# A two-layer decoder trunk: mixer reordered, casts moved, a pair of tap matrices and the output weights given other places and times

### Which function is being tuned?

```python
def reference(x, c, ...):
    sc = jax.nn.silu(c)
    for l in range(2):
        mod = sc @ mod_w[l] + mod_b[l]
        sh1, sc1, g1, sh2, sc2, g2 = [m[:, None, :] for m in jnp.split(mod, 6, axis=-1)]
        h = rms_norm(x, mix_pre_g[l]) * (1.0 + sc1) + sh1
        z = h @ w_in[l]                                # 1024 -> 1792
        z_a, z_b, z_c = split(z)                       # 768, 768, 256
        y_a = spatial_gating(gelu(z_a), ...)           # 128 x 128 masked, 6 heads
        y_b = conformer_conv(z_b, ...)                 # a * sigmoid(g), 31 taps, layer norm, silu
        y_c = multiscale_pool(z_c, ...)                # trailing means over 2/4/8/16 tokens
        y = concatenate([rms_norm(y_a, ga), rms_norm(y_b, gb), rms_norm(y_c, gc)])
        x = x + g1 * rms_norm(y @ w_out[l], mix_post_g[l])
        h = rms_norm(x, ffn_pre_g[l]) * (1.0 + sc2) + sh2
        u = causal_depthwise_conv(h @ ffn_up[l], ...)  # 1024 -> 5632, 3 taps
        ug, uv = split(u)
        y = (gelu(ug) * uv) @ ffn_down[l]
        x = x + g2 * rms_norm(y, ffn_post_g[l])
    return x
```

### Which lines change?

- Layer 0's 19 cast jobs are spread anew: 1, 1, 2, 2, 4, 4 in tiles 1 to 6, none in tile 7, two after the convolution's last group, three in the first feed-forward tile.
- The third pair of tap matrices lies over the gate weights (R1), zeroed after the last gate product. The output weights come in two parts: chunks 0 to 2 where the whole load was, chunks 3 to 7 after the convolution's last group; in layer 0 the two casts stand ahead of this part in the queue.
- In tiles 1 to 7, chunks 0 to 3 of `pre_scale` move from DVE to ACT. On DVE `pre_norm` and the branch scale change places. The sum of branch C uses the bank SF instead of a turn in the ring.
- In layer 1's tile 0 the squares of tile 1 come after the gate evictions, its sum on PE after the fourth gate block instead of the second, and the pooling sums ahead of the adds of squares on POOL.
- At the end of each layer's last tile the residual adds (`add_f`) are on DVE, each behind its `post_f`, and the x loads wait for them one by one. The last tile's sum of squares is formed by DVE in four parts.

```diff
+FIRST = [0, 0, 1, 2, 4, 6, 10, 14, 14]
...
+def scaled(i, c):
+    l, t = divmod(i, NT)
+    if t > 0 and c < 4:
+        return "act", 4 * (i - l - 1) + c + 1
+    return "dve", 4 * (i + l) + c + 1
...
-    TZP = [... R4b[:, 0:5120], R4b[:, 5120:10240], R2[:].bitcast(BF16)[:, 0:5120])]
+    TZP = [... R4b[:, 0:5120], R4b[:, 5120:10240], R1b[:, 3072:8192])]
...
+    def stat_bank(kind):
+        return SF if kind in ("C", "fpost") else SM
...
# PE
-                            pe.wait_ge(v_ht, 8 * i + kc + 1)
+                            eng, n = scaled(i, kc)
+                            pe.wait_ge(a_ht if eng == "act" else v_ht, n)
...
-                    if tb == (3 if i == 0 else 1) and t < NT - 1:
+                    if tb == (3 if t == 0 else 1) and t < NT - 1:
                         stat("pre", i + 1)
...
-                    pe.wait_ge(d_wout, 16 * (l + 1))
+                    pe.wait_ge(d_wout, 32 * (l + 1))
...
# ACT
+            def pre_scale(i):
+                l, t = divmod(i, NT)
+                b = x_load(1, l, t)[0]
+                act.wait_ge(v_xr, 2 * i + 1)
+                if i >= 2:
+                    act.wait_ge(*ready(("u", i - 2, 2)))
+                for c in range(4):
+                    act.activation(out=HTM[:, i % 2, c, :], in_=X[:, b, c, :], func=AF.Identity, scale=DV[:, l, c:c + 1],
+                                   bias=MOD[:, l, c:c + 1]).then_inc(a_ht, 1)
...
-                    if more:
-                        for q in range(4):
-                            pre_square(i + 1, q)
...
-                if i == 0:
-                    rstd("pre", 1)
+                if t == 0:
+                    if l > 0:
+                        for q in range(4):
+                            pre_square(i + 1, q)
+                    rstd("pre", i + 1)
...
+                if more:
+                    pre_scale(i + 1)
...
# DVE
-                for c in range(8):
+                for c in range(4 if t > 0 else 0, 8):
...
+            def add_f(i, m):
+                b = x_load(2, i // NT, i % NT)[0]
+                v.wait_ge(v_yf, 4 * i + m + 1)
+                v.tensor_tensor(out=YF[:, 2 * m:2 * m + 2, :], in0=X[:, b, 2 * m:2 * m + 2, :], in1=YF[:, 2 * m:2 * m + 2, :], op=ALU.add).then_inc(x_out, 1)
...
                     for m in range(4):
                         post_f(i - 1, m)
+                        add_f(i - 1, m)
...
-                if t < NT - 1 and i > 0:
-                    pre_norm(i + 1, 0)
                 gated(l, i, 2)
                 gated(l, i, 3)
+                if 0 < t < NT - 1:
+                    pre_norm(i + 1, 0)
...
-                if t > 0:
-                    branch_scale(l, i - 1, "C")
...
                 if t < NT - 1:
                     pre_norm(i + 1, 1)
+                if t > 0:
+                    branch_scale(l, i - 1, "C")
+                if t < NT - 1:
                     pre_scale(i + 1)
...
# POOL
             def cast_jobs(l, t, part, parts):
-                for job in JOBS[JPT * t:JPT * t + JPT][part::parts]:
+                jobs = JOBS[JPT * t:JPT * t + JPT] if l > 0 else JOBS[FIRST[t]:FIRST[t + 1]]
+                for job in jobs[part::parts]:
                     cast_job(l, job)
...
+            def pool_sums(i):
...
-                if l > 0 and t == 0:
-                    for m in range(4):
-                        add_f(i - 1, m)
+                if t == 0:
+                    pool_sums(i)
...
+                    if i == 0 and j in (0, 3, 5):
+                        cast_job(0, JOBS[16 + (0, 3, 5).index(j)])
...
-                g.wait_ge(*ready(("u", i0 + NT - 1, 2)))
-                g.memset(R2[:, 0:2560], 0.0).then_inc(g_zero, 1)
-                g.dma_start(out=WOUT, in_=wout_d[l]).then_inc(d_wout, 16)
+                g.wait_ge(*ready(("ga", i0 + NT - 1, 3, 1)))
+                g.memset(R1[:, 1536:4096], 0.0).then_inc(g_zero, 1)
+                g.dma_start(out=WOUT[:, 0:3], in_=wout_d[l, :, 0:3]).then_inc(d_wout, 16)
                 add_pairs("C", i0 + NT - 1, 0)
                 add_pairs("A", i0 + NT - 1, 0)
+                g.wait_ge(*ready(("cv", l, NG - 1)))
+                if l == 0:
+                    for job in JOBS[14:16]:
+                        cast_job(0, job)
+                g.dma_start(out=WOUT[:, 3:8], in_=wout_d[l, :, 3:8]).then_inc(d_wout, 16)
...
# SP
-                        sp.wait_ge(g_fx, 4 * i)
+                        src = source(1, l, 1)
                         for h in range(4):
-                            x_part(x_load(1, l, 1)[0], source(1, l, 1), h)
+                            sp.wait_ge(x_out, 4 * (i - 1) + h + 1)
+                            x_part(x_load(1, l, 1)[0], src, h)
```

More of the change, by code:

```diff
@@ L61, in sums @@
 def sums(kind, i):
-    return 4 if kind in ("post", "fpre") and i % NT == 0 else SUMS[kind]
+    return 4 if kind in ("post", "fpre") and i % NT == 0 or (kind, i) == ("fpost", L * NT - 1) else SUMS[kind]
 def stat_order():
@@ L87 @@
 ST = {s: n for n, s in enumerate(STATS)}
-SN = [sum(k != "C" for k, _ in STATS[:n]) for n in range(len(STATS))]
 PAIR0, SUM0, SUM_OF_PAIR, STAT_OF_SUM = {}, {}, [], []
@@ L111, in ring_order @@
                 keys += [("ga", i, b, h) for h in range(2)]
-                if b == 2 and t > 0:
-                    keys.append(("st", i - 1))
             keys += [("u", i, c) for c in range(3)]
@@ L124, in ring_order @@
             n += 1
-            if g == 7:
-                out.append((("st", l * NT + NT - 1), n % 6))
-                n += 1
         for t in range(-1, NT):
@@ L263, in build @@
     R4b = R4[:].bitcast(BF16)
-    TZP = [t.rearrange("p (s u q) -> p s u q", s=2, q=16) for t in (R4b[:, 0:5120], R4b[:, 5120:10240], R2[:].bitcast(BF16)[:, 0:5120])]
+    TZP = [t.rearrange("p (s u q) -> p s u q", s=2, q=16) for t in (R4b[:, 0:5120], R4b[:, 5120:10240], R1b[:, 3072:8192])]
     TZ = [TZP[n // 2][:, n % 2] for n in range(2 * RT)]
@@ L349, in build @@
     v_ht = sem("v_ht")
+    a_ht = sem("a_ht")
     v_yts = sem("v_yts")
@@ L378, in build @@
     x_add = sem("x_add")
-    g_fx = sem("g_fx")
+    x_out = sem("x_out")
     def ready(key):
@@ L386, in freed @@
         return fb[b], n + 1
+    def stat_bank(kind):
+        return SF if kind in ("C", "fpost") else SM
     def stat_done(n):
-        kind, i = STATS[n]
-        return ready(("st", i)) if kind == "C" else (p_st, SN[n] + 1)
+        return p_st, n + 1
     def stat_read(n):
-        kind, i = STATS[n]
-        return freed(("st", i)) if kind == "C" else (a_ln, SN[n] + 1)
+        return a_ln, n + 1
     def out_bank(key):
@@ L440, in stat @@
                 n = ST[(kind, i)]
[L441 to L447, removed]
+                out = stat_bank(kind)[:]
+                same = [s for s in range(n) if stat_bank(STATS[s][0]) is stat_bank(kind)]
+                if same:
+                    pe.wait_ge(*stat_read(same[-1]))
                 if kind == "fpost" and i < (L - 1) * NT:
@@ L453, in stat @@
                     mm = pe.matmul(out, lhsT=onesb[:], rhs=BT[:, b, :] if nb == 4 else BS[:, (b0 + b) % 3, :], start=b == 0, stop=b == nb - 1)
-                mm.then_inc(p_ring if kind == "C" else p_st, 1)
+                mm.then_inc(p_st, 1)
             def mod_group(g):
@@ L587, in mod_quarter @@
                     i = l * NT + t
-                    last = ("fpost", i - 1) if t > 0 else ("A", i + NT - 1)
+                    last = ("fpost", i - 1) if t > 0 else ("C", i + NT - 1)
                     pe.wait_ge(*stat_read(ST[last]))
@@ L715, in rstd @@
                     act.wait_ge(*rstd_used(*STATS[n - 3]))
[L716 to L721, removed]
+                act.activation(out=SS[:, n % 3, :], in_=stat_bank(kind)[:], func=AF.Ln, scale=1.0 / DIV[kind], bias=EPS).then_inc(a_ln, 1)
                 act.wait_ge(*stat_read(n))
@@ L795, in mixer_in @@
                         act.activation(out=VST[:, 4, :], in_=VST[:, 4, :], func=AF.Exp, scale=-0.5).then_inc(a_var, 1)
-                        if more and i > 0:
+                        if more and t > 0:
                             rstd("pre", i + 1)
@@ L1126, in mixer_in @@
                     sgu_bias()
-                    pre_norm(1, 0)
-                if t > 0:
-                    branch_scale(l, i - 1, "C")
+                if t == 0:
+                    pre_norm(i + 1, 0)
                 if t == 0:
@@ L1316, in ffn @@
                                                 op=ALU.add).then_inc(v_mq, 1)
+                if i == L * NT - 1:
+                    for q in range(4):
+                        add_pair("fpost", i, q)
                 if l + 1 < L and not more:
@@ L1397, in _ @@
                 post_f(L * NT - 1, m)
+                add_f(L * NT - 1, m)
         @block.gpsimd
@@ L1470, in add_f @@
                 g.wait_ge(v_yf, 4 * i + m + 1)
-                g.tensor_tensor(out=YF[:, 2 * m:2 * m + 2, :], in0=X[:, b, 2 * m:2 * m + 2, :], in1=YF[:, 2 * m:2 * m + 2, :], op=ALU.add).then_inc(g_fx, 1)
```

(29 more changed lines are left out.)

### Where does the old version spend its time?

How to read it: one execution, slowest core, us unless ns; L and a number is a source line. 1 busy time by engine, 2 the same in 40 slices (tenths; PEclk the granted TensorE clock), 3 DMA queues, 4 the chain that set the end, 5 groups by cost and what they waited for, 6 DMA issues and landing times.

```text
span 3212.5 us, 52724 instructions; the slowest of 8 cores (3184.5 to 3212.5 us)
## 1 busy us (share of the span) xinstructions
PE 2744.9 (85%) x14852; PEld 1319.2 (41%) x14852; DVE 2189.6 (68%) x3701; ACT 1877.0 (58%) x2845; POOL 1495.9 (47%) x1025
## 2 busy tenths in 40 slices
PE   3746874999999999999976888589999999999996
PEld 1423362444444444444433445334444444444432
DVE  2846845768677686866757886376868677687673
ACT  2534624675757667576535663367675766767652
POOL 2523521447465564755544552024546455464543
PEclk9979966999999999999998997689999999999998
DMA  9789465578696776856933214724545455454542
GB/s 184 135 142 151 104 144 173 135 185 216 173 226 187 209 182 194 215 168 188 237 95 124 74 43 107 217 82 153 182 155 176 162 176 177 159 182 147 172 156 100
DMA packets 170484, 512.80 MB, mean 160 GB/s; under 512 B 17680, under 2 KB 55440, under 8 KB 167696
## 3 DMA queue, kind: packets, MB, share of 16 engines
q1 hardware_dynamic: 149120, 437.81, 42.7%
q0 software_dynamic: 21088, 71.62, 15.8%
HBM read 524.36 MB, written 91.37 MB: 192 GB/s over the span
## 4 chain that ended last, share of the span: by engine, by line
PE 56%; DVE 12%; ACT 10%; issue 8%; DMA 6%; SPq 3%; POOL 3%; another core or an unknown queue 2%; DVEq 0%; ACTq 0%; POOLq 0%
PE P L628 28%; PE P L604 10%; PE P L580 6%; PE P L503 4%; DVE R L1299 2%; DMA R<-down_b 2%; ACT R L874 2%; DVE R L1093 2%; DMA R<-taps_b 1%; DVE X L1003 1%; PE P L488 1%; DMA X<-x_fm 1%; DVE R L1065 1%; PE P L515 1%
## 5 line engine op out<-in xcount | busy, mean ns | idle before, releaser
L628 PE MATMUL P<-R 128*128 128x512 bf16 x5632 | 1279.7, 382 | 87.8 <-DVE R L1302 57.8
L628 PEld LDWEIGHTS P<-R 128*128 128x128 bf16 x5632 | 544.8, 98 | 770.1 <-issue 144.3
L890 ACT ACTIVATE R<-P,PV 128x510 f32<-128x510 f32 x704 | 541.0, 775 | 522.3 <-PE P L628 483.3
L1553 POOL TENSOR_TENSOR R<-R 128x512 bf16<-128x512 f32 x352 | 452.9, 1287 | 693.5 <-ACT R L895 683.2
L604 PE MATMUL P<-R 128*128 128x512 bf16 x2816 | 623.7, 379 | 6.9 <-DMA R<-down_b 6.9
L1302 DVE SCALAR_TENSOR_TENSOR R<-P,PV,R 128x510 f32<-128x510 f32 x704 | 526.6, 748 | 75.4 <-DVE R L1299 2.7
L1299 DVE SCALAR_TENSOR_TENSOR R<-P,PV,R 128x511 f32<-128x511 f32 x704 | 527.7, 750 | 50.3 <-DVE R L1294 1.1
L1419 POOL TENSOR_TENSOR SQ<-SQ 128x1024 f32<-128x1024 f32 x120 | 298.2, 2485 | 513.3 <-ACT SQ L923 283.0
L604 PEld LDWEIGHTS P<-R 128*128 128x128 bf16 x2816 | 274.6, 98 | 338.7 <-issue 10.5
L1294 DVE SCALAR_TENSOR_TENSOR R<-P,PV,CORR 128x2 f32<-128x2 f32 x704 | 148.9, 211 | 285.8 <-ACT R L890 284.9
L580 PE MATMUL P<-R 128*128 128x512 bf16 x1024 | 243.4, 383 | 1.7 <-ACT R L820 1.7
(11 more groups left out here) (155 smaller groups left out, 3048.5 us busy)
## 6 DMA issues: line engine op xcount, KB each, us to landing
R<-up_b SPq DMA_DIRECT2D x352, 512.0 KB, 4.1
R<-down_b SPq DMA_DIRECT2D x128, 512.0 KB, 5.0
X<-x_fm SPq DMA_DIRECT2D x64, 512.0 KB, 14.1
X<-xs_s SPq DMA_DIRECT2D x64, 512.0 KB, 5.6
R<-down_b SPq DMA_DIRECT2D x64, 384.0 KB, 4.1
up_b<-up_c POOLq DMA_DIRECT2D x22, 1024.0 KB, 15.0
xs_s<-R SPq DMA_DIRECT2D x32, 512.0 KB, 11.0
out_fm<-R SPq DMA_DIRECT2D x32, 512.0 KB, 6.8
```

Source lines behind the costliest of these rows:

```text
L628: mm = pe.matmul(P[:, 2 * (j % 2) + g, :], lhsT=WU[s][:, kc, g * 128:(g + 1) * 128], rhs=HTF[:, kc, :], start=kc == 0, stop=kc == 7)
L890: act.activation(out=ACC[:, n % 3, g, 2:T], in_=P[:, 2 * (j % 2) + g, 2:T], func=AF.Identity, scale=PV[:, l, PV_FW + 88 + jj:PV_FW + 89 + ...
L1553: g.tensor_tensor(out=AT[:, j - 1, :], in0=ACC[:, k % 3, 0, :], in1=ACC[:, k % 3, 1, :], op=ALU.mult).then_inc(g_at, 1)
```

### How fast was the old version?

| | us |
|---|---|
| time, median of 3 runs | 3221.51 (3219.6 to 3488.34) |
| profiled execution's own time | 3214.01 |
| its span on the slowest core | 3212.5 |
| PE busy | 2744.9 (85%) |
| DVE busy | 2189.6 (68%) |
| ACT busy | 1877.0 (58%) |
| POOL busy | 1495.9 (47%) |

### Did it help?

The edit saved 2.7% of the run time.

The changed kernel takes 3136.78 us, the median of 4 runs (3133.57 to 3324.48), against 3221.51 before; the ratio of after to before is 0.9732, with a 95% interval of 0.9709 to 0.9756.

A forecast was written before the change was run, and what follows sets the result against it. The prediction took layer 0's mixer to stall on x loads held up by casts and modulation weights, and the mixer elsewhere to run through DVE. 45 + 18 + 14 - 6 + 7 + 3 = 81 us off 3221.5 gave 3140 us, between 3105 and 3180.

The forecast's parts named there:

- behind the convolutions: Layer 0, after the convolution: the remaining five eighths of the output weights, behind two casts, may hold the output projection; 6 us lost.
- casts leave the stalled tiles: Layer 0's mixer: casts and modulation weights hold up the x load; spreading the casts removes 45 of some 62 us.
- scale moved to ACT: Mixer tiles, chain through DVE: four pre_scale chunks a tile go to ACT, 26 us at most, 18 us taken.
- the boundary of the layers: Between the layers, x load of 10.95 us behind four GpSimd adds: earlier adds and a later sum give 7 us.
- start of the convolutions: Convolution start: the 2.24 us memset leaves the path and the 18.74 us tap transfer shrinks; 7 us a layer, 14 together.
- end of the kernel: Kernel's end: the POOL add of 2.34 us and its follower go, the adds run on DVE; 3 us gained.
- The strongest way to the other side: Casts stop x and taps in tiles 5 to 7 for 62 us; late output weights hold both projections some 20 us each; 3235 us.

### Why was the prediction right, and where it was not?

The forecast was 3140 us within 3105 to 3180; 3136.78 were measured. The main cause of the gain was named: x of the next tiles waited behind the casts of layer 0's weights. The change gives those casts other tiles, and with the old schedule put back into the changed kernel the two waits for x returned (61.6 us instead of about 12), layer 0's mixer took 353.5 us instead of 307.9, and the kernel stood at 0.9816 of before instead of 0.9732. That the total fits so closely is luck: two large errors met, 16.7 us too little lost behind the convolutions and 11.0 us too little won at the end.

| term | forecast, us | measured, us |
|---|---|---|
| casts leave the stalled tiles | -45 | -45.6 |
| scale moved to ACT, and the boundary of the layers | -18 and -7 | -27.5 together |
| start of the convolutions | -14 | -16.3 |
| behind the convolutions | +6 | +22.7 |
| end of the kernel | -3 | -14.0 |

The -45.6 are the mixer of layer 0 with the old schedule put back (353.5 us) against the changed one; the -27.5 are what is left of the two mixers' gain, 7.8 us in layer 0 and 19.7 in layer 1.

- **The stops in layer 0's mixer.** The forecast took 39.73 and 22.61 us of standing still, held that 45 would go, and that the rest would stay with the four jobs in each of tiles 5 and 6. It is 45.6 by the old schedule put back, and 42.0 by the new schedule put alone into the kernel before. Its reason, that the later tiles load no modulation weights, fits tiles 5 and 6 only: tiles 3 and 4 load them, and gave up one cast each. What the traces show is that from 125 to 184 us, around the load of x for tile 4, six casts were issued before and two after, while from 150 to 300 us it was nine in both. The part of the modulation weights themselves was not tried. What stayed is one wait of 9.4 to 14.1 us, in tile 5, which took 42.7 us beside neighbours of 35.2 and 35.7. The median landing time of a part of x fell from 43.6 to 16.8 us. From 200 to 225 us, in the first stop, PE was idle and its granted clock was 0.50, that is 1.2 GHz; the same 25 us after the change, with PE busy for 21.2 of them, show a mean of 0.86.
- **Four chunks of the scale from DVE to ACT.** 18 of at most 26 us were forecast. With them back on DVE the two mixers lost 23.3 us, so the claim that DVE bounds a mixer tile is shown. By the ratios of the whole kernels it is 17 us, about the 18. ACT, feared to give part of it back, does so to some degree: it takes 0.80 us for a chunk where DVE took 0.53, and PE waited 10.6 us for its chunks between 1700 and 1900 us.
- **The boundary.** 7 us were forecast from earlier adds and a later sum. Layer 1's tile 0 went from 61.1 to 54.5 us, 6.6 less. PE, which had waited 32.5 us for the squares' sums between 1655 and 1760 us, now waits 10.0 us for them and 11.0 for DVE's gate (1615 to 1720 us). Neither the earlier adds nor the later sum was tried alone.
- **The start of the convolutions.** 14 us were forecast, 7 a layer; 9.2 and 7.1 were measured. The wait of PE for taps in layer 0 fell from 15.9 to 6.2 us. Which part of the gain the earlier zeroing brought and which the smaller first load of output weights was argued, not tried alone.
- **Behind the convolutions: the step that was mis-sized most.** It said that the late output weights behind two casts may hold the output projection for 6 us in layer 0. Layer 0 lost 19.3 us and layer 1 lost 3.4. The output weights explain only 5.3 of it, as PE's wait, which is close to the forecast's 6; another 13.3 PE waited for an eviction of ACT, which stood behind a reload of convolution rows. The forecast missed that the same two casts share the DMA engines with the store of the last convolution rows, for which this reload waits: it took 35.6 us to land instead of 13.9, and DVE sat idle 28.3 us for the reload in layer 0 against 8.3 before. With the two casts moved on into the feed-forward block this stretch fell from 87.3 to 71.5 us, the block did not grow, and the kernel reached 0.9684 of before. That leaves 3.5 us in layer 0, as the 3.4 of layer 1. There, with no cast, the store took 24.2 us to land instead of 14.2, and DVE waited 12.9 us for the reload instead of 8.7. The late part of the output weights now travels beside this store and is the likely cause; with the new cast schedule alone, the weights loaded as before, layer 1 still shows 14.2 us. No run tried that part alone.
- **The end: mis-sized too, at 3 for 14.0 us.** The forecast counted the removed POOL add of 2.34 us with its follower, and gave the move of the residual adds from GpSimd to DVE next to nothing. The first part was right: 3.8 us of the 14.0 are left when only the residual adds go back. With those adds back on GpSimd the end grew by 10.2 us. Of this, 6.8 us are GpSimd's closing drain, which showed in the chain of waits before only as the bare name of the engine's queue on the line that opens the block, 4.38 us long; a single wait of GpSimd for DVE's last add, without any work, costs these 6.8 us. The other 3.4 are the adds themselves.
- **The strongest way to the other side** (x and the taps stopped in tiles 5 to 7 for all of the 62 us, 20 us lost behind each convolution, 3235 us) came true in one of its parts, layer 0's loss behind the convolution. The stop for x came back for some 12 us only.

### What carries over to other kernels?

A transfer that casts weights costs nothing in the program's order of engines and yet sets when an activation lands: count how many of them are issued just before and beside each load that the engines will wait for, and give them to tiles where few others stand, as near to their first use as is safe. Moving them behind a stage boundary is not free either, when the boundary itself goes through memory and back. Before the end, look at which engine does its last work last; in this kernel it must not be GpSimd, whose closing drain made 6.8 us of the span.

### What did the runs show of the hardware that was not expected?

GpSimd's drain at the end of the block took 9.46 us with nothing before it but a wait. A drain here is the instruction that closes the block on each engine. In the kernel before it ended 9.98 us after GpSimd's last add: the add ended at 3202.27, the drain at 3212.25 and the span at 3212.48. The last row of the chain of waits names it only as the engine's queue, with the 4.38 us up to the end of the last add:

```profile
3197.89 4.38 POOLq L429
```

DVE's, ACT's and PE's drains ended with their last instruction. In the changed kernel GpSimd's drain ended at 3099.92 us, under the last down products, and cost nothing.

The adds of the last tile show a second thing. This is the timeline of the kernel before (start us, length us, engine, line), where the four norms of DVE and the four adds of GpSimd overlap:

```profile
3188.86 8.92 DVE L1086 TENSOR_TENSOR R<-R,SS 128x1024 f32<-128x1024 f32 x4 [35.96 <-ACT SS L723]
3190.23 12.04 POOL L1471 TENSOR_TENSOR R<-X,R 128x1024 f32<-128x1024 f32 x4 [4.95 <-DVE R L1086]
```

and this is one norm and one add of the changed kernel, where both are on DVE:

```profile
3120.57 1.23 DVE L1095 TENSOR_TENSOR R<-R,SS 128x1024 f32<-128x1024 f32 x1 [3.37 <-ACT SS L720]
3121.89 1.23 DVE L1101 TENSOR_TENSOR R<-X,R 128x1024 f32<-128x1024 f32 x1
```

Side by side with GpSimd, DVE needed 8.92 us for four norms, where it needs 1.23 us for one; alone it does four norms and four adds in 9.94 us (3120.57 to 3130.51). The Trainium skill, "SBUF — State Buffer", section "SBUF: two separate sides", says that a DVE instruction with two inputs in SBUF and a GpSimd instruction that reads it hold a port pair for the whole instruction, one after the other; the two rows agree with that: together they last 13.4 us (3188.86 to 3202.27), about what four norms of 1.23 us and four adds of 2.33 us, the length of the last one, which ran beside nothing, would take one after the other (14.2 us).
